# One transformer layer with 64 routed experts: all experts ranked by size, 51 blocks instead of 52, the largest three first

## What was changed

All 64 experts are ranked. The three largest have places 0 to 2, with room for 256, 192 and 192 rows, and their five blocks come first. Then come 31 places of 128 rows and 30 of 64, in the order one pair, two plain blocks. The loads of experts 0 and 1 ahead of the ranking are gone. After the ranking the weights of places 0 and 1 are loaded, with the store of the first shared row tile between them and the other three stores behind them.

```diff
-FIXED, WIDE, PLAIN = 2, 3, 29
-CAPS = [3 * HALF] * FIXED + [4 * HALF, 3 * HALF, 3 * HALF] + [P] * PLAIN + [HALF] * (E - FIXED - WIDE - PLAIN)
+WIDE, PLAIN = 3, 31
+CAPS = [4 * HALF, 3 * HALF, 3 * HALF] + [P] * PLAIN + [HALF] * (E - WIDE - PLAIN)
...
-    wide = [((2, 0), (2, 1)), ((2, 2), (2, 3)), ((3, 0), (3, 1)), ((4, 0), (4, 1)), ((3, 2), (4, 2))]
-    plain = [((p, 0), (p, 1)) for p in range(FIXED + WIDE, FIXED + WIDE + PLAIN)]
-    pairs = [((p, 0), (p + 1, 0)) for p in range(FIXED + WIDE + PLAIN, E, 2)]
-    blocks = [((0, 0), (0, 1)), ((1, 0), (1, 1)), ((0, 2), (1, 2))]
+    blocks = [((0, 0), (0, 1)), ((0, 2), (0, 3)), ((1, 0), (1, 1)), ((2, 0), (2, 1)), ((1, 2), (2, 2))]
+    plain = [((p, 0), (p, 1)) for p in range(WIDE, WIDE + PLAIN)]
+    pairs = [((p, 0), (p + 1, 0)) for p in range(WIDE + PLAIN, E, 2)]
     while pairs or plain:
         blocks += pairs[:1] + plain[:2]
         pairs, plain = pairs[1:], plain[2:]
-        if len(pairs) == 7:
-            blocks += wide
-            wide = []
...
-    adj[0:FIXED] = [2.0 ** 21, 2.0 ** 20]
...
-            for e in range(FIXED):
-                sp.dma_start(gu_flat[e][:, 0:2048], gate_v[e]).then_inc(ld_gu[e], 16)
-                sp.dma_start(gu_flat[e][:, 2048:4096], up_v[e]).then_inc(ld_gu[e], 16)
...
-            for e in range(FIXED):
-                sp.dma_start(dn_flat[e], down_v[e]).then_inc(ld_dn[e], 16)
-
...
             sp.wait_ge(perm_done, 1)
+            load_gu(0)
+            load_dn(0)
+            store_sh(0)
+            load_gu(1)
+            load_dn(1)
+            for t in range(1, NT):
+                store_sh(t)
             load_gu(2)
-            store_sh(0)
             sp.wait_ge(sh_gu, NT)
             sp.wait_ge(log_mm, NT)
             load_dn(2)
-            for t in range(1, NT):
-                store_sh(t)
             load_gu(3)
```

## The program it belongs to

```python
scores = jax.nn.sigmoid(xt @ w_router)               # 512 x 64
sel = scores + router_bias                           # best 4 of 8 groups kept
_, idx = lax.top_k(sel, 8)                           # 8 experts for each token
wts = take(scores, idx); wts = wts / wts.sum() * 2.5
for e in range(64):                                  # rows of the tokens that chose e
    y = (silu(rows @ w_gate[e]) * (rows @ w_up[e])) @ w_down[e]
    out = out.at[tok].add(y * wr[:, None])
shared = (silu(xt @ ws_gate) * (xt @ ws_up)) @ ws_down
x_new = layer_norm(ALPHA * x_mid + g2 * (out + shared), ln2_g, ln2_b)
```

## The kernel as it stood

| | us |
|---|---|
| median of 3 runs (1148.32 to 1154.53) | 1154.02 |
| the profiled execution, its own time | 1156.71 |
| its span in the profile | 1154.8 |
| TensorE busy in it | 1007.4 (87%) |
| VectorE busy | 476.0 (41%) |
| GpSimd busy | 243.2 (21%) |

### Profiler output for the unedited kernel

One profiled execution on the slowest core, in us unless ns is written; L12 is line 12 of the kernel. 1 busy time (PEld: TensorE's weight loads), 2 busy tenths in 40 slices (PEclk: granted clock), 3 DMA queues, 4 the chain that ended last, 5 costly groups with the idle time before them and its releaser, 6 DMA issues.

```text
span 1154.8 us, 12616 instructions
## 1 busy us (share of the span) xinstructions
PE 1007.4 (87%) x4354; PEld 505.2 (44%) x4355; DVE 476.0 (41%) x1137; ACT 227.7 (20%) x416; POOL 243.2 (21%) x138
## 2 busy tenths in 40 slices
PE   5898878999899989999969979889999996999940
PEld 3344535777445534444434434334444442444410
DVE  0347856777265662233222313313333321332216
ACT  2124444555300201111101101101111110111101
POOL 1036767000000010221212212111221211221113
PEclk9799988999999998999989989989999998999975
DMA  9914425400300456899999989989679997999515
GB/s 362 392 59 173 179 85 233 178 2 1 117 19 37 164 214 244 306 400 376 389 355 392 381 317 373 393 309 356 191 249 408 391 379 293 396 377 346 189 37 202
DMA packets 55910, 296.37 MB, mean 257 GB/s; under 512 B 12066, under 2 KB 12322, under 8 KB 28834
## 3 DMA queue, kind: packets, MB, share of 16 engines
q1 hardware_dynamic: 32228, 199.02, 43.0%
q10 hardware_dynamic: 8640, 62.92, 13.2%
q0 software_dynamic: 14976, 33.59, 11.8%
HBM read 280.79 MB, written 35.65 MB: 274 GB/s over the span
## 4 chain that ended last, share of the span: by engine, by line
PE 59%; DMA 25%; DVE 9%; issue 3%; ACT 2%; SPq 1%; POOL 0%; POOLq 0%; DVEq 0%; ACTq 0%
DMA ring<-in_w_up_dram 18%; PE psum L1071 14%; PE psum L1213 11%; PE psum L1077 6%; PE psum L1047 5%; DVE stat L1350 4%; DMA xm<-h_rows,gidx 4%; PE psum L976 3%; PE psum L937 3%; PE psum L1231 3%; PE psum L988 3%; PE psum L1000 3%; PE psum L1189 3%; DMA ring<-in_w_in_dram 1%; DMA xres<-in_x_dram 1%
## 5 line engine op out<-in xcount | busy, mean ns | idle before, releaser
L1071 PE MATMUL psum<-ring,lnr 128*128 128x512 f32 x416 | 184.4, 597 | 0.2 <-issue 0.2
L1213 PE MATMUL psum<-ring,lnr 128*64 128x512 f32 x480 | 131.4, 635 | 22.1 <-DMA ring<-in_w_up_dram 22.1
L589 POOL DMA_INDIRECT acc_rows<-xm,sidx x52 | 83.0, 1597 | 281.5 <-DVE sidx L1673 238.4
L1661 DVE SCALAR_TENSOR_TENSOR pmix<-psum,iw,pmix 128x256 f32<-128x256 f32 x52 | 25.2, 484 | 271.5 <-ACT pmix L826 271.5
L1071 PEld LDWEIGHTS psum<-ring,lnr 128*128 128x128 f32 x416 | 77.9, 192 | 88.2 <-issue 88.2
L1680 DVE TENSOR_TENSOR xm<-psum,bc 128x1024 f32<-128x1024 f32 x52 | 63.7, 1225 | 98.5 <-PE psum L1077 67.2
L809 ACT ACTIVATE lnr<-psum 128x512 f32<-128x512 f32 x104 | 56.4, 595 | 233.2 <-PE psum L1189 233.2
L543 POOL TENSOR_TENSOR bc<-ring,bc 128x4096 f32<-128x4096 f32 x8 | 72.9, 9114 | 106.4 <-ACT ring L692 106.4
L826 ACT ACTIVATE pmix<-psum 128x256 f32<-128x256 f32 x52 | 19.9, 383 | 370.7 <-PE psum L1071 214.7
L1077 PE MATMUL psum<-ring,vr 128*128 128x512 f32 x200 | 92.3, 604 | 0.0
L1213 PEld LDWEIGHTS psum<-ring,lnr 128*64 128x64 f32 x480 | 41.3, 146 | 88.1 <-issue 88.1
(11 more groups left out here) (243 smaller groups left out, 1329.0 us busy)
## 6 DMA issues: line engine op xcount, KB each, us to landing
ring<-in_w_gate_dram SPq DMA_DIRECT2D x52, 1024.0 KB, 14.1
ring<-in_w_up_dram SPq DMA_DIRECT2D x52, 1024.0 KB, 33.5
ring<-in_w_down_dram ACTq DMA_DIRECT2D x30, 1024.0 KB, 10.9
kq<-in_w_down_dram ACTq DMA_DIRECT2D x30, 1024.0 KB, 12.5
ring<-in_w_mod_dram SPq DMA_DIRECT2D x8, 2048.0 KB, 7.2
xres<-in_w_gate_dram SPq DMA_DIRECT2D x12, 1024.0 KB, 15.8
xres<-in_w_up_dram SPq DMA_DIRECT2D x12, 1024.0 KB, 30.5
ring<-in_w_mod_dram SPq DMA_DIRECT2D x8, 1024.0 KB, 8.9
```

Of the source, the lines that this page charges most:

```text
L589: nc.gpsimd.indirect_dma_start(out=acc_rows, out_offset=bass.IndirectOffsetOnAxis(ap=sidx[:, i % 2:i % 2 + 1], axis=0), in_=ysb[i % 2], in ...
L1071: last = mm(PS[bank].rearrange("p (u f) -> p u f", u=2), lhs(c), w[:, :, c, :], start=(c == 0), stop=(c == DC - 1))
L1213: last = mm(PS[i % 2][r, :].rearrange("p (u f) -> p u f", u=2), x[:, P * c + HALF * h:P * c + HALF * h + HALF], w[h][:, :, c, :], start=(c ...
```

## A guess before measuring

A tie of TensorE and the weight stream was taken as the bound. First pair at 500.0, then 117.4, 329.6 and 114.6 put the last pair at 1061.6; 94.3 more gave 1155.9, forecast as 1156 us, range 1143 to 1172.

## On the chip

Change in run time: +3.4%.

The changed kernel takes 1194.52 us (median of 4 runs, 1192.6 to 1197.63) against 1154.03 us in the same comparison: ratio 1.0337, 95% interval 1.0306 to 1.0368, some 40 us slower. The span of its profiled execution is 1190.8 us, 36.0 us longer than before's 1154.8.

The account below looks back on a forecast made before the run.

Parts of the forecast that it names:

- The end of the sum: From the last pair to the end of the span: before's 70.8 us, 94.3 with two more plain blocks, ending at 1155.9.
- The overflow: A formerly fixed expert larger than its ranked place allows; would add tens of us, no chance of its own given.
- The later start: Before the first block: shared-row stores queue behind 6 MB of new weights, about 4 us later, first pair at 500.0.
- The hole in the stream at 450 to 460 us: DMA engines nearly idle there, at 17%, with buffers full; the moved 6.3 MB, some 16 us of stream, mostly fill it.
- From the first pair to the last: Middle blocks: three steps as before, 117.4 us, eight at 41.2, 329.6, last three 114.6; last pair starts at 1061.6.
- The eight paced steps: Middle blocks: three blocks need four experts' weights, so the stream sets the pace, 41.2 us a step, 329.6 in all.
- The block saved pays for the catch-up: Whole block sequence: one block less, 11.7 us of TensorE, offsets the stream's lost half-way catch-up; total 1 us above before's span.

## Looking back

### Why the prediction was wrong

The forecast was 1156 us, within 0.5% of before, with a range of 1143 to 1172; measured were 1194.5 us, 3.4% slower.

The main cause of the outcome is an extra part behind the blocks. The kernel before had room for 192 rows or more at five experts, the two with fixed places and three of the ranked ones (256 at the largest of these). The change gives more than 128 to three only. With these inputs the fourth largest expert has more than 128 tokens, so its remaining rows are done at the end, with its weights fetched again, and nothing runs beside them. With the excess rows left out the changed kernel took 1163.0 us instead of 1194.5: 31.5 of the 40 us. With room for 192 rows at the five largest, 52 blocks and nothing left out, no part ran and it took 1172.0 us. The second cause is the place of the new weight loads in the queue: with the four stores of shared rows issued ahead of them the changed kernel took 1182.8 us, 11.7 less. With both edits it took 1154.2 us, ratio 0.9983 (0.9969 to 0.9998) to before.

Point by point:

- **The end of the sum: from the last pair on, 70.8 us as in before, and 94.3 with two more plain blocks.** This is the step that failed. It took 125.8 us, and 1161.6 - 1065.97 = 95.6 us with the excess rows left out. The term was 31.5 us too small, of the 34.9 us by which the span of 1190.8 passes the 1155.9 forecast. The sum silently took over from before that no expert overflows. The overflow was named, but only as a risk of "tens of us" on the way, and did not widen the range to hold it: 1156 + 31 lies beyond 1172. The diff had the evidence: places with more than 128 rows fell from five to three. That the tail of before had no part in it told only that five were enough.
- **The later start, estimated at 4 us.** Right mechanism, half the size: block 0 began 8.2 us later. The store that the last shared tile waits for had 3 MB of weights right ahead of it and landed after 13.8 us, and the tile waited 10.45 us instead of 2.63. The prediction named this queue but gave no working for its 4 us; what counted was the weights right ahead of that one store.
- **The hole in the stream at 450 to 460 us, which the two experts' new loads were to fill for the most part.** Right. The DMA share there rose from 0.17 to 1.01, and moving the same loads behind the ranking in the kernel before cost only 4.5 us (ratio 1.0041), with the delayed store in it.
- **From the first pair to the last: three steps of three blocks in 117.4 us, eight paced by the weights in 329.6, the last three in 114.6.** Right. After shows 114.7 (503.44 to 618.18), 329.7 (618.18 to 947.83) and 117.1 (947.83 to 1064.96), together 561.5 for 561.6 forecast. The eight paced steps bear the mechanism out: the stream sets the pace of three blocks with four experts' weights. That the whole agrees to 0.1 us is luck, as the first three steps were 2.7 us shorter and the last three 2.5 us longer than forecast.
- **The block saved pays for the catch-up that the wide blocks gave the stream in the middle.** Right in the sum: with the excess left out and the stores ahead of the loads the kernel gained 2.0 us of the 11.7 that a block costs, while its block 0 started 2.7 us earlier than before's because of the stores. So the exchange itself was about even. TensorE waited 46.8 us for weights in it, 41.0 in before. Two kernels of 52 blocks that both load the first weights behind the ranking tell the catch-up apart: with all wide blocks first it took 10.6 us more from block 0 to the last pair than with five of them in the middle. That the lost 10.6 us are the stream's catch-up alone is not shown: the waits for weights differ by 7.1 us (46.0 and 38.9).

### What to carry to other kernels

When a change cuts a fixed capacity, first look for the slow path that catches what no longer fits: here one extra part with no rows in it, put behind the blocks of the kernel before, cost 26 us, and the real one 31.5 us, while a regular block costs 10 to 12. Where the large blocks stand matters too: brought forward out of the middle they cost about as much as the block that was saved. And when large loads are moved, look at the small transfers behind them in the same queue that someone waits for: putting the same loads behind the stores instead of ahead of them gained 9 to 12 us.

### What the runs showed of the hardware

- The scatter of the last block's rows took 6.5 us with the DMA engines nearly free (DMA share 0.23 from 1119 to 1126 us, excess left out). It took 11.3 us in the changed kernel, where 3 MB of weight loads had been issued up to 1.5 us ahead of it on another engine's queue (share 0.75 from 1118 to 1130), and the extra part's gather starts only behind it.
- After the pause of 14.6 us ahead of the extra part, gate and up took 8.62 us, against 6.87 us in an undisturbed block (both 16 matmuls); the granted clock from 1110 to 1160 was 0.74 on average, and 0.50, its lower level of 1.2 GHz, from 1120 to 1130, where TensorE did nothing (start and end of the stretch, length, busy us of TensorE, its weight loads, VectorE, ScalarE and GpSimd with their instructions, granted clock, DMA share, GB/s):

```profile
1110.00:1160.00 50.00, 19.02 (x46) 8.66 (x46) 6.56 (x16) 2.75 (x4) 5.85 (x5) 0.74 0.23 74
...
1120.00:1130.00 10.00, 0.00 (x0) 0.00 (x0) 0.41 (x3) 0.00 (x0) 0.00 (x0) 0.50 0.72 274
```
